# Three quarters of the merged tokens and of the residual transposed on VectorE in 32x32 blocks instead of on TensorE

## The diff under test

The panels 0 to 2 of the merged tokens and of the residual are transposed by VectorE: a 128x128 block becomes 16 blocks of 32x32, of which each is read from one group of 32 partitions and written to another. One instruction turns a 32-partition source group into one destination group for all four channel blocks and both token halves of a panel (32x256 elements); sixteen make a panel, spread over four units. The turned data lie in SBUF, in the place where the low part comes to lie, and ScalarE and VectorE read them there. Panel 3 of both stays on TensorE.

```diff
+        uT, _ = place("uT", [P, KD, 2, SEQ], u_at)
...
+            def panel_hi(j):
+
+                act.wait_ge(panel_turned, j + 1)
+                for k in range(4 * j, 4 * j + 4):
+                    act.activation(uHL[:, k, 0, :], uT[:, k, 1, :], ACT.Identity,
+                                   scale=pcol("ffn_norm", k)).then_inc(uh_ready, 1)
...
-                act.activation(mH[:, 4 * i:4 * i + 4, :], ps[:, M:M + 4, 0:SEQ],
+                act.activation(mH[:, 4 * i:4 * i + 4, :],
+                               ps[:, M:M + 4, 0:SEQ] if i == 3 else acts[:, KD + 4 * i:KD + 4 * i + 4, :],
                                ACT.Copy).then_inc(mh_ready, 1)
...
-                if u in (22, 25, 28):
-                    merged_hi((22, 25, 28).index(u))
+                if u in (23, 27, 31):
+                    merged_hi((23, 27, 31).index(u))
...
-                    if u == 6 and j:
-                        norm_hi("ffn_norm", KD, j - 1)
+                    if u == 7 and j:
+                        panel_hi(j - 1)
...
+            def blocks_turned(dst, src, q):
+
+                for j in range(P // B32):
+                    last = ve.transpose(dst[j * B32:(j + 1) * B32, :, :, q * B32:(q + 1) * B32],
+                                        src[q * B32:(q + 1) * B32, :, :, j * B32:(j + 1) * B32])
+                return last
+
+            def merged_turn(i, q):
+
+                if q == 0:
+                    ve.drain()
+                if i == 0 and q == 0:
+                    ve.wait_ge(unit_used, (M_IT - 1) * M_UN + (U_M + 16))
+                dst = acts[:, KD + 4 * i:KD + 4 * i + 4, :].rearrange("p i (t n) -> p i t n", t=TT)
+                src = mraw[:, :, i * W5:(i + 1) * W5].rearrange("p t (i n) -> p i t n", i=4)
+                last = blocks_turned(dst, src, q)
+                if q == P // B32 - 1:
+                    last.then_inc(m_turned, 1)
...
-                if u in (22, 25, 28):
-                    merged_lo((22, 25, 28).index(u))
+                if 19 <= u < 31:
+                    merged_turn((u - 19) // 4, (u - 19) % 4)
+                if u in (24, 28):
+                    merged_lo((24, 28).index(u))
+            merged_lo(2)
...
+                    if 3 <= u < 7 and j:
+                        panel_turn(j - 1, u - 3)
+                    if u == 0 and j > 1:
+                        panel_lo(j - 2)
...
-                    if u == 6 and j:
-                        norm_lo("ffn_norm", KD, j - 1)
+            panel_lo(2)
...
-                if u in (18, 21, 24):
-                    turn_merged((18, 21, 24).index(u))
...
-                    if u == 3 and j:
-                        turn_panel(j - 1)
```

More of the change, by code:

```diff
@@ L61 @@
 W5 = 512
+B32 = 32
 U_KV = 0
@@ L223, in build @@
         panel_added, rb_ready, rt_turned = sem("panel_added"), sem("rb_ready"), sem("rt_turned")
+        panel_turned = sem("panel_turned")
         norm_turned, uh_ready, u_ready = sem("norm_turned"), sem("uh_ready"), sem("u_ready")
@@ L464, in tile_hi @@
             def tile_hi(name, base, k):
-                act.wait_ge(norm_turned, base + k + 1)
+                act.wait_ge(norm_turned, base + k % (4 if base else KD) + 1)
                 act.activation(uHL[:, k, 0, :], ps[:, M + k % 4, 0:SEQ], ACT.Identity,
                                scale=pcol(name, k)).then_inc(uh_ready, 1)
+            def panel_hi(j):
[3 more added lines that the diff above has]
+                                   scale=pcol("ffn_norm", k)).then_inc(uh_ready, 1)
             def norm_hi(name, base, panel):
@@ L1255, in merged_lo @@
                 ve.wait_ge(mh_ready, i + 1)
-                ve.tensor_tensor(mL[:, 4 * i:4 * i + 4, :], ps[:, M:M + 4, 0:SEQ],
+                ve.tensor_tensor(mL[:, 4 * i:4 * i + 4, :],
+                                 ps[:, M:M + 4, 0:SEQ] if i == 3 else acts[:, KD + 4 * i:KD + 4 * i + 4, :],
                                  mH[:, 4 * i:4 * i + 4, :].bitcast(F32), ALU.subtract).then_inc(ml_ready, 1)
+            def blocks_turned(dst, src, q):
[13 more added lines that the diff above has]
+                    last.then_inc(m_turned, 1)
             last = (M_IT - 1) * M_UN
@@ L1276, in add_panel, with panel_turn, panel_lo @@
                 ve.tensor_tensor(h1[:, :, cols], h1[:, :, cols], ps[:, pair:pair + 2, :], ALU.add).then_inc(panel_added, 1)
+            def panel_turn(j, q):
+                dst = uT[:, 4 * j:4 * j + 4, 1, :].rearrange("p i (t n) -> p i t n", t=TT)
+                src = h1[:, :, j * W5:(j + 1) * W5].rearrange("p t (i n) -> p i t n", i=4)
+                if q == 0:
+                    ve.drain()
+                for r in range(P // B32):
+                    last = ve.transpose(dst[r * B32:(r + 1) * B32, :, :, q * B32:(q + 1) * B32],
+                                        src[q * B32:(q + 1) * B32, :, :, r * B32:(r + 1) * B32])
+                if q == P // B32 - 1:
+                    last.then_inc(panel_turned, 1)
+            def panel_lo(j):
+                for k in range(4 * j, 4 * j + 4):
+                    ve.wait_ge(uh_ready, KD + k + 1)
+                    ve.scalar_tensor_tensor(out=uHL[:, k, 1, :], in0=uT[:, k, 1, :], scalar=pcol("ffn_norm", k),
+                                            in1=uHL[:, k, 0, :].bitcast(F32), op0=ALU.mult,
+                                            op1=ALU.subtract).then_inc(u_ready, 1)
             for j in range(4):
@@ L1437, in turn_norm @@
             def turn_norm(src, base, k):
-                if base + k >= 4:
-                    pe.wait_ge(u_ready, base + k - 3)
+                if not base and k >= 4:
+                    pe.wait_ge(u_ready, k - 3)
                 for t in range(TT):
@@ L1727, in turn_merged @@
                 pe.wait_ge(merged, i + 1)
-                if i:
-                    pe.wait_ge(ml_ready, i)
                 for k in range(4 * i, 4 * i + 4):
```

## What the kernel has to compute

```python
# SEQ = 256 tokens, D_MODEL = 2048, everything float32, one layer
u = rms_norm(h, attn_norm_w)
z, xbc, dt_raw, q, k, v, gate_logits = jnp.split(u @ w_in, IN_SPLITS, axis=-1)
...
y_ssm  = y @ w_ssm_out                                # 4096 -> 2048
y_attn = sliding_window_attention(q, k, v, sinks) @ w_attn_out
g_ssm, g_attn = jnp.split(jax.nn.sigmoid(gate_logits), 2, axis=-1)
merged = g_ssm * y_ssm + g_attn * y_attn              # the merged tokens, 256 x 2048
h = h + merged @ w_o                                  # the residual, 256 x 2048
u = rms_norm(h, ffn_norm_w)
h = h + conv_ffn(u, w_ffn_in, ffn_conv_w, ffn_conv_b, w_ffn_out)
return rms_norm(h, final_norm_w)
```

## The kernel as it stood

| | |
|---|---|
| median of three runs | 1935.86 us |
| the profiled execution, its own time | 1935.83 us |
| span of its trace | 1934.1 us |
| TensorE matmul busy | 1918.0 us (99%), 10258 matmuls |
| VectorE busy | 1264.0 us (65%) |
| ScalarE busy | 1083.7 us (56%) |
| chain that ended last | TensorE 98%, VectorE 1%, ScalarE 1% |
| granted TensorE clock, mean | 0.999 of full speed |

### Profiler output for the unedited kernel

How to read it: one execution, slowest core, us unless ns; L and a number is a source line. 1 busy time by engine, 2 the same in 40 slices (tenths; PEclk the granted TensorE clock), 3 DMA queues, 4 the chain that set the end, 5 groups by cost and what they waited for, 6 DMA issues and landing times.

```text
span 1934.1 us, 28955 instructions
## 1 busy us (share of the span) xinstructions
PE 1918.0 (99%) x10258; PEld 1630.2 (84%) x10258; DVE 1264.0 (65%) x1534; ACT 1083.7 (56%) x1474; POOL 34.4 (2%) x79
## 2 busy tenths in 40 slices
PE   9999999999999999999999999999999999999998
PEld 7888888888887878888888888888888888888886
DVE  6777788777868974544444555766766767745444
ACT  6567766677657764444344444666666666534443
POOL 1000000000000100000000000000000000000000
PEclk9999999999999999999999999999999999999999
DMA  7666666656655437666666565666666666665554
GB/s 244 189 192 177 196 190 192 191 171 196 200 153 138 132 127 213 194 192 194 193 193 195 175 229 191 201 184 186 194 191 190 187 186 191 188 200 193 192 193 141
DMA packets 294839, 361.53 MB, mean 187 GB/s; under 512 B 13104, under 2 KB 217968, under 8 KB 293360
## 3 DMA queue, kind: packets, MB, share of 16 engines
q1 hardware_dynamic: 294768, 360.59, 60.8%
HBM read 358.38 MB, written 2.16 MB: 186 GB/s over the span
## 4 chain that ended last, share of the span: by engine, by line
PE 98%; DVE 1%; ACT 1%; issue 0%; DMA 0%; DVEq 0%; SPq 0%; POOLq 0%; POOL 0%; ACTq 0%
PE ps L1405 35%; PE ps L1407 18%; PE ps L1390 14%; PE ps L1392 13%; PE ps L1391 13%; PE ps L1598 1%; PE ps L1526 1%; PE ps L1539 1%; PE ps L1550 0%; PE ps L1599 0%; PE ps L1587 0%; PE ps L1442 0%; DMA raw<-w_in 0%; ACT hi L449 0%; PE ps L1477 0%
## 5 line engine op out<-in xcount | busy, mean ns | idle before, releaser
L870 DVE TENSOR_TENSOR lo<-raw,hi 128x1024 fp32r<-128x1024 f32 x656 | 799.6, 1224 | 525.5 <-ACT hi L449 518.5
L1405 PE MATMUL ps<-uHL,hi 128*128 128x512 f32 x2944 | 1034.8, 396 | 0.3 <-ACT sgs L666 0.3
L449 ACT ACTIVATE hi<-raw 128x1024 fp32r<-128x1024 f32 x656 | 686.8, 1055 | 514.1 <-PE ps L1392 382.5
L1407 PE MATMUL ps<-uHL,lo 128*128 128x256 f32 x2944 | 823.7, 280 | 0.0
L1405 PEld LDWEIGHTS ps<-uHL,hi 128*128 128x128 f32 x2944 | 551.7, 187 | 130.6 <-issue 5.0
L1407 PEld LDWEIGHTS ps<-uHL,lo 128*128 128x128 f32 x2944 | 555.9, 189 | 0.0
L1392 PE MATMUL ps<-hi,aL 128*128 128x512 f32 x384 | 149.5, 389 | 0.0
L1392 PE MATMUL ps<-hi,hL 128*128 128x512 f32 x352 | 136.9, 389 | 0.0
L1391 PE MATMUL ps<-lo,hH 128*128 128x512 f32 x352 | 136.9, 389 | 0.0
L1390 PE MATMUL ps<-hi,hH 128*128 128x512 f32 x352 | 136.9, 389 | 0.0
L454 ACT ACTIVATE hb<-ps 128x512 f32<-128x512 f32 x92 | 54.7, 595 | 121.5 <-PE ps L1407 121.5
(11 more groups left out here) (195 smaller groups left out, 1654.7 us busy)
## 6 DMA issues: line engine op xcount, KB each, us to landing
raw<-w_in SPq DMA_DIRECT2D x265, 512.0 KB, 4.2
raw<-w_ffn_in SPq DMA_DIRECT2D x176, 512.0 KB, 3.8
raw<-w_ffn_out SPq DMA_DIRECT2D x88, 512.0 KB, 4.4
raw<-w_ssm_out SPq DMA_DIRECT2D x64, 512.0 KB, 4.4
raw<-w_attn_out SPq DMA_DIRECT2D x32, 512.0 KB, 4.3
raw<-w_o SPq DMA_DIRECT2D x32, 512.0 KB, 4.3
rows_b<-cum_rows SPq DMA_DIRECT2D x8, 1024.0 KB, 6.7
x_tok<-x SPq DMA_DIRECT2D x8, 256.0 KB, 6.5
```

The costliest lines, as they stand in the source:

```text
L449: act.activation(hi[:, s % SLOTS, :], raw[:, s % SLOTS, :], ACT.Copy).then_inc(hi_ready, 1)
L870: ve.tensor_tensor(lo[:, s % SLOTS, :], raw[:, s % SLOTS, :], hi[:, s % SLOTS, :].bitcast(F32), ALU.subtract).then_inc(lo_ready, 1)
L1405: pe.matmul(ps[:, pair + c, :], w_hi, uHL[:, kk].rearrange("p a n -> p (a n)"), start=kk == 0, stop=False)
L1407: last = pe.matmul(ps[:, pair + c, 0:SEQ], w_lo, uHL[:, kk, 0, :], start=False, stop=kk == k - 1)
```

## Measured

Run time stayed within half a per cent, down by 0.14%.

The change brings 2.4 us of the 4.9 that were forecast: 1933.63 us median of 22 runs (1931.73 to 1935.02) against 1936.05 us of the kernel before, also 22 runs; the ratio is 0.9986, with a 95% interval of 0.9980 to 0.9992 (1.5 to 3.9 us). The profiled execution took 1931.73 us with a span of 1930.0 us, the shortest of the 22.

A forecast was written before the change was run, and what follows sets the result against it. The prediction took TensorE to bound the kernel: 1935.9 us before, minus 5.3 for six groups of transposes, plus 0 to 2 us of waits for VectorE, gave a forecast of 1931.0 us, between 1929.3 and 1935.0.

The forecast's parts named there:

- What TensorE would save: TensorE's matmul stream: six groups of eight transposes leave it, 0.89 us each, 5.3 us in all, all on the path.
- VectorE has room in the residual's panels: VectorE, residual's panels: with eight units each, their block transposes fit.
- What the merged panels would lose: Twelve units of the merged panels: VectorE needs 2.6 to 2.95 us per unit against 2.7; loss 0 to 2 us.
- the lead of some 6 us: VectorE's weight subtraction runs nearly three units ahead of its use, which covers a lag of about 6 us.
- The sum of the prediction: Whole kernel: 1935.9 - 5.3 + 0 to 2 us, with 1931.0 us forecast.
- The estimate: VectorE's block transposes of 32x256: 0.35 to 0.43 us each, four per unit, 1.4 to 1.7 us per unit.
- The rival that was named: Twelve merged units: transposes of about 0.6 us or more, TensorE waits about 10 us, 1940 us; slower by over 0.2%: 0.12.

## Afterwards

### Why the prediction was right in direction and mis-sized

**What TensorE would save: right.** A group of eight transposes was priced at 0.89 us from the spacing of matmul starts, six of them at 5.3 us. With only the residual's three groups moved, the stage of the `w_o` product went from 90.80 to 88.11 us in the trace: 0.90 us a group.

**That VectorE has room in the residual's panels: right.** There a panel has eight units for its sixteen transposes; TensorE waited for nothing there, and the gain came whole.

**What the merged panels would lose: this step failed.** The prediction took 0 to 2 us for the loss, leaning to almost none, because it priced a block transpose at 0.35 to 0.43 us and let the lead of some 6 us, by which the weight subtraction runs ahead of its use, cover the lag: no low part was to be late, and at 0.43 us the last gate multiply by some 2 us. The loss was 2.4 us: 1.33 us at the last gate multiply, which frees the accumulators for the product with `w_o` (TensorE idle for 2.65 us in place of 1.32), and 1.04 us at three units whose low part came late. That is the main cause of the measured outcome: three groups of transposes left TensorE in the merge's stage, worth 2.67 us, and the stage became 0.23 us shorter. With the merged half of the change alone the kernel took 1935.45 us against 1936.01; with the residual's half alone, 1932.53 us. The 2.96 us that the trace gained and the 2.37 us lost in these waits make up the 5.3 us that were counted on. The sum of the prediction ends at 1932.6 us at the latest, and the kernel took 1933.63: it lies in the stated range, up to 1935.0, by that range's margin beyond the sum. By the ratio it is 0.14% faster, a result within 0.2%, which had been given a chance of 0.24, against 0.64 for more than 0.2%.

**Why it was mis-sized.** A block transpose took 436 ns, and the next began 0.45 us after it. VectorE's instruction groups after, 1060 to 1225 us (count, busy us, mean ns, idle before):

```profile
L881 DVE TENSOR_TENSOR lo<-raw,hi 128x1024 fp32r<-128x1024 f32 x59 | 71.7, 1223 | 20.2 <-ACT hi L452 19.6
L1274 DVE STREAM_TRANSPOSE acts<-mraw 32x256 f32<-32x256 f32 x48 | 20.9, 436 | 1.1
```

The estimate came from a copy of 425 ns. Two full-width operations in a row start 1.14 us apart though each lasts 1.22; the block transposes have no such overlap (four in a row end after 1.78 us), nor has the subtraction in front of them (1.25 us from its start to theirs). So a unit costs VectorE 3.05 to 3.09 us, not 2.6 to 2.95, and it falls behind TensorE's 2.72 us by a third of a microsecond in each of the twelve units. After ten of them, which also held two subtractions of merged panels of 1.14 us each, the low parts were 5.9 us behind (33.05 us against TensorE's 27.2). That used up the lead: the next three low parts came late, and a third subtraction of a merged panel stood ahead of the last gate multiply. With one of the three merged panels back on TensorE, VectorE caught up in time, no low part was late, and the kernel took 1930.93 us against 1935.88 before: more work on TensorE, and twice the gain. With all three panels on VectorE and only the last gate multiply moved ahead of two operations that had time, it took 1931.09 us against 1936.01.

The Trainium skill bears on this. On its page "VectorE: DVE Perf Modes", section "Two Vector instructions with no wait between them", it states as a model that an instruction is held until all earlier ones have ended when its input starts in another quadrant of 32 partitions than the last one read, or its output in another than the last one written. Here each transpose writes to another quadrant than the last, and the trace agrees: 436 ns long and 0.45 us apart, where full-width operations overlap by 0.08 us. No run has transposes that stay in one quadrant, so another reason for the missing overlap is not excluded.

**The rival that was named**, a transpose of 0.6 us or more and 1940 us, did not come about; the mechanism in it, VectorE overfull for twelve units, did, at a smaller size.

**A theory that was not borne out.** From the first two traces it looked as if TensorE's longer pause at the last gate multiply also cost it its clock in most runs. With that pause lengthened in the kernel before by a spare multiply on VectorE, from 1.32 to 2.45 us, the kernel took 1936.80 us against 1936.01, the stage grew by 1.13 us, which is the pause, and the granted clock of the profiled execution stayed at 1.00 in all stages behind it. Its other executions have only a mean clock: six of eleven at 0.998, with 15 of 31 of the kernel before at 0.998 or below.

**What stays open.** The traces make the change worth 2.96 us and the medians 2.42; both lie in the interval of 1.5 to 3.9 us. The medians of the halves do not add up as their stages do: the residual's half alone gained 3.48 us (2.70 in its trace), so that by the medians the merged half, added to it, costs 1.1 us, where by the traces it gains 0.24. Executions of one kernel differ by 1 to 4 us, part of it ahead of the changed stretch, which began between 1056.99 and 1058.90 us in the seven traces. The profiled execution of the change is the shortest of its 22. The seven with a mean granted clock of 0.999 took 1932.5 us on average, the 15 at 0.998 or 0.997 took 1934.0; every profiled execution is at 0.999, so no trace shows what the longer ones lose, or whether the clock is its cause.

### What to carry to other kernels

Work moved from the engine that bounds the kernel to an idle one is worth its price only if the idle one has room in that very stretch: compare its time per step with the step of the bounding engine, and count the lead in microseconds against the whole lag, one-off operations included. VectorE was busy for 65% of the span before the change, and with it ran out of room in a stretch of 47 us. Where it does, moving a part, or putting the operation that others wait for ahead of those that have time, beats moving all: with two merged panels of three (and the residual's) the kernel gained 4.95 us, with all three 2.42.

### What the runs showed of the hardware

A VectorE transpose of 32x256 float32 took 436 ns, about as long as a 128x256 copy out of PSUM (425 ns) that handles four times the elements. So a 128x128 block, turned in sixteen 32x32 pieces with two instructions' worth of time (16 instructions make 8 blocks), costs VectorE 0.87 us, and eight blocks 7 us, where TensorE gave up 0.89 us for all eight, between matmuls.

A wait of the waits view understates a late operand: of 1.04 us lost at three late low parts it lists 0.2 us, as it counts from the end of the matmul before (0.39 us behind its start, where plain starts are 0.23 us apart) and leaves out the slow second step; the spacing of starts shows all of it.
